# The first of the last three downward slots: second token block directly behind the first, in two of three feed-forward networks

## The diff under test

In network 0 and in network 1 the second half of slot TURNS - 3 moves from behind the first half of slot TURNS - 1 to directly behind its own first half. The number of instructions and their operands stay as they are. Network 2 is not changed.

```diff
@@ -668,9 +668,9 @@
     feed_forward(0)
     down_half(0, TURNS - 3, 0)
+    down_half(0, TURNS - 3, 1)
     down_half(0, TURNS - 2, 0)
     down_half(0, TURNS - 1, 0)
-    down_half(0, TURNS - 3, 1)
     down_half(0, TURNS - 2, 1)
     pe.wait_ge(sig("x_added"), 3)
     turn(CONV, c.x_res[:, 0, :], 0)
@@ -702,9 +702,9 @@
     feed_forward(1)
     down_half(1, TURNS - 3, 0)
+    down_half(1, TURNS - 3, 1)
     down_half(1, TURNS - 2, 0)
     down_half(1, TURNS - 1, 0)
-    down_half(1, TURNS - 3, 1)
     down_half(1, TURNS - 2, 1)
     pe.wait_ge(sig("normed"), 7)
     turn(FOXKV, c.scr[0], 0)
```

## The program it belongs to

```python
# first block, end: network 0, then an RMS norm and the residual
f = (jax.nn.silu(h @ w_ffn_gate[l]) * (h @ w_ffn_up[l])) @ w_ffn_down[l]
x = x + rms_norm(f, post_ffn_norm[l])
# second block: network 1 (l = 0) and network 2 (l = 1), each followed by a layer norm
y = swiglu(h, ffn_w_gate[l], ffn_w_up[l], ffn_w_down[l])
x = layer_norm(DEEPNORM_ALPHA * x + g2[:, None, :] * y, ln2_g[l], ln2_b[l])
```

## Baseline

| | before |
|---|---|
| time, median of 3 runs | 925.13 us (924.57 to 928.09) |
| time of the profiled execution | 925.97 us |
| its span | 924.7 us |
| TensorE matmul busy | 894.1 us, 97% |
| VectorE busy | 747.6 us, 81% |
| ScalarE busy | 508.8 us, 55% |
| mean granted TensorE clock | 0.996 |
| chain that ended last: TensorE, VectorE, ScalarE, issue | 75%, 14%, 5%, 5% |

### One profiled run, no edit

One profiled execution on the slowest core, in us unless ns is written; L12 is line 12 of the kernel. 1 busy time (PEld: TensorE's weight loads), 2 busy tenths in 40 slices (PEclk: granted clock), 3 DMA queues, 4 the chain that ended last, 5 costly groups with the idle time before them and its releaser, 6 DMA issues.

```text
span 924.7 us, 13024 instructions
## 1 busy us (share of the span) xinstructions
PE 894.1 (97%) x5152; PEld 769.5 (83%) x5152; DVE 747.6 (81%) x1078; ACT 508.8 (55%) x715; POOL 55.3 (6%) x122
## 2 busy tenths in 40 slices
PE   5999989999999999999999999999999999999996
PEld 4899879888888898879888888778877898888885
DVE  5678779888886799988989886889788898675566
ACT  6787675444445654456445444676466664454452
POOL 0300000000010000001000010010000001000000
PEclk9999999999999999999999999999999999999999
DMA  5565829988885497548988975256653787556521
GB/s 210 195 257 202 308 110 364 368 307 330 296 311 197 158 386 266 211 156 317 356 311 321 343 296 217 91 205 228 218 192 149 286 341 273 187 187 238 183 91 46
DMA packets 33549, 224.45 MB, mean 243 GB/s; under 512 B 4224, under 2 KB 4752, under 8 KB 7504
## 3 DMA queue, kind: packets, MB, share of 16 engines
q1 hardware_dynamic: 22208, 155.33, 44.5%
q0 software_dynamic: 10960, 67.92, 20.0%
q10 hardware_dynamic: 320, 0.37, 0.1%
HBM read 222.54 MB, written 1.06 MB: 242 GB/s over the span
## 4 chain that ended last, share of the span: by engine, by line
PE 75%; DVE 14%; ACT 5%; issue 5%; DMA 1%; SPq 0%; ACTq 0%; DVEq 0%
PE ps L396 24%; PE ps L426 20%; PE ps L395 10%; PE ps L463 4%; DVE lo L1285 4%; PE ps L412 3%; PE ps L443 2%; ACT hi L818 2%; PE ps L414 2%; PE ps L507 2%; DVE landing L1362 2%; PE ps L398 1%; DVE lo L1294 1%; PE ps L498 1%; DVE work L1338 1%
## 5 line engine op out<-in xcount | busy, mean ns | idle before, releaser
L1285 DVE TENSOR_TENSOR lo<-landing,hi 128x2048 fp32r<-128x2048 f32 x134 | 304.3, 2287 | 38.2 <-ACT hi L818 38.0
L396 PE MATMUL ps<-xs_a,hi 128*128 128x512 f32 x816 | 282.0, 396 | 0.0
L818 ACT ACTIVATE hi<-landing 128x2048 fp32r<-128x2048 f32 x134 | 252.9, 1907 | 12.5 <-DMA landing<-in_weights 9.2
L395 PE MATMUL ps<-xs_a,lo 128*128 128x256 f32 x714 | 199.1, 279 | 0.0
L396 PEld LDWEIGHTS ps<-xs_a,hi 128*128 128x128 f32 x816 | 147.3, 188 | 28.8 <-issue 0.5
L395 PEld LDWEIGHTS ps<-xs_a,lo 128*128 128x128 f32 x714 | 134.6, 189 | 4.6
L1362 DVE SCALAR_TENSOR_TENSOR landing<-landing,work 128x1024 f32<-128x1024 f32 x112 | 132.4, 1220 | 1.1 <-DMA landing<-in_ada 1.1
L396 PE MATMUL ps<-xs_b,hi 128*128 128x512 f32 x368 | 127.6, 396 | 0.0
L426 PE MATMUL ps<-hi,xs_b 128*128 128x512 f32 x416 | 115.9, 390 | 0.1
L426 PEld LDWEIGHTS ps<-hi,xs_b 128*128 128x128 f32 x416 | 77.8, 188 | 16.0 <-ACT work L882 0.5
L395 PE MATMUL ps<-xs_b,lo 128*128 128x256 f32 x322 | 89.8, 279 | 0.0
(11 more groups left out here) (282 smaller groups left out, 1315.0 us busy)
## 6 DMA issues: line engine op xcount, KB each, us to landing
landing<-in_weights SPq DMA_DIRECT2D x146, 1024.0 KB, 5.6
landing<-in_ada POOLq DMA_DIRECT2D x56, 1024.0 KB, 5.2
work<-gate_rows POOLq DMA_DIRECT2D x4, 512.0 KB, 4.2
work<-in_ln_g POOLq DMA_DIRECT2D x4, 512.0 KB, 4.8
work<-in_ln_b POOLq DMA_DIRECT2D x4, 512.0 KB, 6.5
x_res<-in_x SPq DMA_DIRECT2D x2, 512.0 KB, 5.1
work<-in_moba_bias POOLq DMA_DIRECT2D x1, 1024.0 KB, 9.7
out<-x_res SPq DMA_DIRECT2D x4, 256.0 KB, 2.1
```

Of the source, the lines that this page charges most:

```text
L395: pe.matmul(out[:, 0:S], lo[:, h, w], xs[:, k, 0, :], start=False, stop=False)
L396: last = pe.matmul(out, hi[:, h, w], xs[:, k, :, :].rearrange("p a n -> p (a n)"), start=(k == 0), stop=(k == KB - 1))
L818: act.activation(c.hi[:, n % NHL, :], c.raw[:, place, :], ACT.Copy).then_inc(sig("w_hi"), 1)
L1285: dve.tensor_tensor(c.lo[:, h, :], c.raw[:, place, :], c.hi[:, h, :].bitcast(F32), ALU.subtract).then_inc(sig("w_lo"), 1)
```

## A guess before measuring

The prediction took TensorE as the bound at the ends of networks 0 and 1, but for one hole. Its terms gave 925.13 - 0.5 - 1.4 = 923.2 us; it predicted 923.3 us, range 921.7 to 925.6.

## Timing with the edit

The kernel needs nearly the same time, 0.26% less.

The changed kernel took 923.04 us in the median of 16 runs (922.68 to 924.72), the kernel before 926.22 us (924.44 to 928.09, 16 runs). The ratio is 0.9974 (95% interval 0.9965 to 0.9982), 2.4 us less: a real gain, and within half a per cent.

What follows compares the result with a forecast made beforehand.

Steps and rivals of the forecast that it cites:

- That TensorE waits in the hole and a ready half fits in: Networks 0 and 1: TensorE waits 1.30 and 1.90 us for the last turn's hidden values; a ready half fills this.
- Network 0, block 0's residual complete 1.07 us later, transposes at 311.35 us behind a wait of 0.5 us: Network 0's end: residual at about 311.35 us instead of 310.28; TensorE waits 0.5 us; transposes at 311.35, not 312.52.
- Network 0, the term of 0.5 us: Network 0's end: transposes 1.2 us sooner, but VectorE's half split (some 1.2 us) comes first, so 0.5 us counted.
- Network 1, wait of 1.6 us before the transposes and 2.2 us sooner: Network 1's end: TensorE, free at 592.86 us, waits 1.6 us for the norm; transposes begin 2.2 us sooner.
- Network 1, the term of 1.4 us: Network 1's end: transposes 2.2 us sooner, but VectorE's half split of 1.23 us stands ahead, so 1.4 us counted.
- The way to a slower kernel: Network 1's new 1.6 us wait, and block 1's transposes: clock falls costing 1.7 us each, making 926.6 us.
- the fifth step: Network 1's gain, counted as 1.4 us, with transposes 2.2 us sooner and VectorE's half split ahead of taking them.

## Afterwards

### Why the prediction was right, and which terms were off

The prediction was 923.3 us, with 921.7 to 925.6 as its range. The measured time is 923.04 us, inside it, 2.4 us less than before by the ratio where 1.9 us were forecast (the terms add up to 925.13 - 0.5 - 1.4 = 923.2 us; the forecast is 0.1 us off its own sum). That the two times agree to 0.3 us is in part luck: the forecast started from the median of three runs, 925.13 us, and the median of 16 is 1.09 us higher, so the low start made up for gains forecast too small (from 926.22 us the same terms would have given 924.3 us).

The main cause, outright: the moved half fills a hole in which TensorE waited for the last turn's hidden values, and that is worth three things, the first and second since it shortens TensorE's path, the third by the clock. In network 0 everything behind it comes 1.17 us sooner (with the change in network 0 alone the kernel's lowest time fell by 1.18 us). In network 1 the order is worth 0.54 us (with the change there alone the lowest time fell by 0.64 us). And in network 1 the filled hole prevents a fall of TensorE's clock that had followed it in some executions, about 1.6 us each time (with the order left alone and seven matmuls of no use put into the hole, the granted clock stayed at 1.00 where it had averaged 0.57, and the next stage's second transposes came 1.58 us sooner; that kernel's median, 927.07 us, showed no gain, as it lost 0.9 us later to a late weight slot, for a reason that stays open). By the levels of the 16 runs each, before had (4 + 2 x 5) / 16 = 0.88 falls per execution and after 7 / 16 = 0.44, so 0.44 x 1.65 = 0.7 us are saved in the mean. 1.17 + 0.54 + 0.7 = 2.4 us, the measured difference of the means (926.05 - 923.60 = 2.45 us). The last term is the least certain, since the share of falls differed between sets of runs (before had 1.03 in all its 29). The two orders alone give 1.7 us, and the lowest times moved by 1.76 us.

The steps, one by one:

- That TensorE waits in the hole and a ready half fits in: right. It was idle for 1.30 and 1.90 us, and after the change it was busy without a break there.
- Network 0, block 0's residual complete 1.07 us later, transposes at 311.35 us behind a wait of 0.5 us: right in kind and close in size. The residual came 0.85 us later (311.13 us) and the transposes at 311.18 us (with the trace's earlier 1.68 us taken off) behind 0.31 us.
- Network 0, the term of 0.5 us: mis-sized, it was 1.17 us. The step that failed was taking off VectorE's split of half a weight slot. The split did stand ahead of reading the transposes, and VectorE's reading came only 0.91 us sooner. But the first low parts, which the next stage's matmuls need, came 1.16 us sooner all the same: in the kernel before, VectorE had to wait 0.25 us for ScalarE's share of the reading there, and now it does not. TensorE had the 2.75 us of the last slot's second half to do meanwhile and then went on without a wait. The path ran through TensorE, and VectorE, late by 0.3 us, had slack.
- Network 1, wait of 1.6 us before the transposes and 2.2 us sooner: right, 1.49 us and 2.18 us.
- Network 1, the term of 1.4 us: it is near the size of the mean, 0.54 + 0.7 = 1.2 us, but not for its reason. The same split was charged with about 0.8 us; it cost 0.06 us (2.36 us from the transposes to the first low parts, before 2.30 us). And the clock fall was taken as a loss of every execution, since the one trace had it. Against an execution with the fall the gain was 2.12 us, against one without it 0.54 us. The two errors nearly cancelled, which is luck.
- The way to a slower kernel, that the new wait of 1.6 us pulls the clock down in its turn: did not happen. The stretch with the wait of 1.49 us and the one behind it are at 1.00 in the traces of the full change and of network 1 alone, and their times show only two levels.

The Trainium skill's statement in TensorE: Matmul & The Clock Gate, section "What's actually happening", that the activity watch is not tied to the kernel's start, is what the fifth step left out: one trace with a fall after 1.90 us of idle time is one draw, as the wait of 1.98 us at 122 us, with a fall in one trace and none in four, shows.

### What to carry to other kernels

Before two traces are laid on each other, look for stretches of low granted clock in both, and take out those that the change cannot have caused; single times on separate levels are a sign of them, and the lowest level tells what the order of the work itself is worth. When independent work is moved into a hole, the price is that it no longer covers a later wait: compute when the awaited result is ready, not how long the cover was. And before a delayed instruction is charged to the sum, ask which engine the next consumer was waiting for; here a split of 1.2 us, put ahead of VectorE's reading of the transposes, delayed the first low parts by less than 0.1 us.

### What the runs showed of the hardware

The cost of an idle hole of TensorE was not its length alone. Behind a hole of 1.90 us the granted clock averaged 0.57 over the next 4 us, and twelve matmuls took 4.4 us instead of 2.7. With the change in network 0 alone the same hole ended 1.1 us sooner; the clock fell there too, but only 1.0 to 1.5 us after matmuls had begun again (1.00 up to 586.5 us, 0.50 from 587.0 us on, where they began at 585.5). Behind waits of 1.30 and 1.49 us no trace showed a fall, and behind 1.98 us at another place it came in one of five traces. What decides it in one execution was not measured.
